# Squares of four channel tiles summed by TensorE, products without use, own first rows ahead of the key weight

## What was changed

For the first two pairs VectorE makes one addition per half (tiles 0 to 3 and 4 to 7), which leaves four channel tiles, and TensorE sums these four. Sixteen products without use (512 columns each, bfloat16, into a bank that is started afresh later) stand on TensorE's queue around the sums and the spread. ScalarE makes shift 0 and the high half of own h of channel tile 0 ahead of the rounding of the first key weight. GpSimd's scaling is cut in two parts of two channel tiles for each pair. The squares of the third pair are made in halves, the second behind the first copies of the values.

```diff
 def squares_done(n):
-    return 2 * (n + 1) if n < 2 else n + 3
+    return 2 * (n + 1) if n < 2 else n + 4
...
-SCALED = [slice(0, 1), slice(1, KT // 2), slice(KT // 2, KT)]
+SCALED = [slice(0, 1), slice(1, KT // 2), slice(KT // 2, 3 * KT // 4), slice(3 * KT // 4, KT)]
...
 # GpSimd
-for n in range(2):
-    x = xt[:, n, SCALED[2], :]
-    rows = rstd_wide[:, n * PT_:(n + 1) * PT_].unsqueeze(1).to_broadcast([P, KT // 2, PT_])
-    nc.gpsimd.tensor_tensor(x, x, rows, ALU.mult).then_inc(xr_ready, 1)
+for channels in SCALED[2:]:
+    for n in range(2):
+        x = xt[:, n, channels, :]
+        rows = rstd_wide[:, n * PT_:(n + 1) * PT_].unsqueeze(1).to_broadcast([P, KT // 4, PT_])
+        nc.gpsimd.tensor_tensor(x, x, rows, ALU.mult).then_inc(xr_ready, 1)
...
 # TensorE
 def first_token_sums(n):
-    pe.wait_ge(first_acc, n + 1)
-    for b in range(2):
-        o = ps[:, FIRST_STAT, 2 * n + b:2 * n + b + 1]
-        last = nc.tensor.matmul(o, squares_of_tile(n)[:, 0, b * P:(b + 1) * P], ones[:, 0:1], start=True, stop=True)
+    for half in range(2):
+        pe.wait_ge(first_acc, 2 * n + half + 1)
+        for k in range(half * KT // 2, half * KT // 2 + 2):
+            for b in range(2):
+                o = ps[:, FIRST_STAT, 2 * n + b:2 * n + b + 1]
+                last = nc.tensor.matmul(o, squares_of_tile(n)[:, k, b * P:(b + 1) * P], ones[:, 0:1],
+                                        start=(k == 0 and b == 0), stop=(half == 1 and k % 2 == 1 and b == 1))
     last.then_inc(stat_done, 1)
...
-for n in range(2):
-    first_token_sums(n)
+def unused_products(count):
+    for _ in range(count):
+        nc.tensor.matmul(ps[:, V_BANK, :], ident_b[:], win_mask[:], start=True, stop=True)
+
+first_token_sums(0)
+unused_products(6)
+first_token_sums(1)
+unused_products(4)
 first_spread()
+unused_products(6)
...
 # ScalarE
 gain_of(0)
 hi_unit(WV[0])
+shift_of(0)
+first_h_of(0, 0, (0,))
 hi_unit(WK[0])
-shift_of(0)
-first_h_of(0, 0)
-first_h_of(1, 0)
+first_h_of(1, 0, (0,))
+first_h_of(0, 0, (1,))
+first_h_of(1, 0, (1,))
...
-squares_of(2)
+third_squares(0)
 for b in range(2):
     first_v_hi_of(b)
+third_squares(1)
...
 # VectorE, for each half of pair n
     dv.wait_ge(sq_done, 2 * n + 1 + half)
-    step_(nc.vector.tensor_tensor(sq[:, k:k + 2, :], sq[:, k:k + 2, :], sq[:, k + 2:k + 4, :], ALU.add))
-    step_(nc.vector.tensor_tensor(sq[:, k, :], sq[:, k, :], sq[:, k + 1, :], ALU.add))
-nc.vector.tensor_tensor(sq[:, 0, :], sq[:, 0, :], sq[:, KT // 2, :], ALU.add).then_inc(first_acc, 1)
+    nc.vector.tensor_tensor(sq[:, k:k + 2, :], sq[:, k:k + 2, :], sq[:, k + 2:k + 4, :], ALU.add).then_inc(first_acc, 1)
```

More of the change, by code:

```diff
@@ L1481, in hi_unit, with third_squares @@
                     nc.scalar.activation(unit_parts(u)[0], raw_rows(u) if u in WK else raw_of(u), ACT.Copy).then_inc(unit_hi, 1)
+                def third_squares(half):
+                    if half == 0:
+                        act.wait_ge(third_x_begun, 16)
+                        act.wait_ge(stat_done, 1)
+                    else:
+                        act.wait_ge(x_loaded[0], 32)
+                    part = slice(half * KT // 2, (half + 1) * KT // 2)
+                    nc.scalar.activation(squares_of_tile(2)[:, part, :], xt[:, 0, part, :], ACT.Square).then_inc(sq_done, 1)
                 def squares_of(n):
                     act.wait_ge(x_loaded[n % 2], 16 * (n // 2 + 1))
[L1485 to L1490, removed]
+                    if n > 2:
                         act.wait_ge(rstd_ready, n - 1)
@@ L1507, in shift_of, with first_h_of @@
                     act.wait_ge(mod_ready, 2 * k + 2)
-                def first_h_of(n, k):
+                def first_h_of(n, k, parts=(0, 1)):
                     act.wait_ge(xr_ready, scaled_parts(n, k))
                     x = xt[:, n, k, :]
-                    nc.scalar.activation(h_of(n)[:, k, 0:PT_], x, ACT.Identity, scale=gain[:, k:k + 1], bias=shift[:, k:k + 1]).then_inc(h_hi if n else own_h_hi, 1)
-                    nc.scalar.activation(x, x, ACT.Identity, scale=gain[:, k:k + 1], bias=shift[:, k:k + 1]).then_inc(x_modulated[n], 1)
+                    if 0 in parts:
+                        nc.scalar.activation(h_of(n)[:, k, 0:PT_], x, ACT.Identity, scale=gain[:, k:k + 1], bias=shift[:, k:k + 1]).then_inc(h_hi if n else own_h_hi, 1)
+                    if 1 in parts:
+                        nc.scalar.activation(x, x, ACT.Identity, scale=gain[:, k:k + 1], bias=shift[:, k:k + 1]).then_inc(x_modulated[n], 1)
                 def h_hi_of(n, tiles):
```

## The program it belongs to

```python
def rms_norm(x, g):
    y = xf * lax.rsqrt(jnp.mean(xf * xf, axis=-1, keepdims=True) + NORM_EPS)
    return (y * g).astype(x.dtype)

ada = c @ w_ada[l] + b_ada[l]
shift, scale, gate = jnp.split(ada, 3, axis=-1)
h = rms_norm(x, g_norm[l]) * (1.0 + scale[:, None, :]) + shift[:, None, :]
proj = h @ w_in[l]
```

## Baseline

| what | value |
|---|---|
| median of three runs | 460.58 us |
| the profiled execution, its own time | 460.55 us |
| its span, slowest core | 458.8 us |
| TensorE products busy | 432.9 us (94%) |
| VectorE, ScalarE, GpSimd busy | 71%, 55%, 33% of the span |
| chain that ended last | TensorE 85%, VectorE 9%, DMA 3% |

### One profiled run, no edit

One profiled execution on the slowest core, in us unless ns is written; L12 is line 12 of the kernel. 1 busy time (PEld: TensorE's weight loads), 2 busy tenths in 40 slices (PEclk: granted clock), 3 DMA queues, 4 the chain that ended last, 5 costly groups with the idle time before them and its releaser, 6 DMA issues.

```text
span 458.8 us, 7813 instructions; the slowest of 8 cores (456.5 to 458.8 us)
## 1 busy us (share of the span) xinstructions
PE 432.9 (94%) x2806; PEld 383.3 (84%) x2810; DVE 327.0 (71%) x639; ACT 254.0 (55%) x468; POOL 151.1 (33%) x182
## 2 busy tenths in 40 slices
PE   3399999999999999999999999999999999999993
PEld 1289999999999999999877888888867777878882
DVE  2696347887878787854498855766688888847866
ACT  3569653342424242431764667776578878874631
POOL 3289831000000000020242415758546756364100
PEclk9999999999999999999999999999999999999998
DMA  7999684587966576434755453788985567937902
GB/s 203 323 331 341 201 266 96 141 232 201 285 170 213 142 226 184 91 96 91 231 183 151 137 185 127 187 264 271 271 285 208 189 226 256 339 102 245 300 3 92
DMA packets 48320, 92.77 MB, mean 202 GB/s; under 512 B 5317, under 2 KB 32389, under 8 KB 45062
## 3 DMA queue, kind: packets, MB, share of 16 engines
q1 hardware_dynamic: 48282, 92.27, 65.4%
HBM read 72.19 MB, written 20.07 MB: 201 GB/s over the span
## 4 chain that ended last, share of the span: by engine, by line
PE 85%; DVE 9%; DMA 3%; ACT 1%; issue 1%; DVEq 0%; SPq 0%; ACTq 0%
PE ps L1076 15%; PE ps L1078 15%; PE ps L1077 15%; PE ps L1112 5%; PE ps L1110 5%; PE ps L1111 5%; PE ps L1385 5%; DMA xt<-in_x_t 3%; PE ps L1367 3%; PE ps L1406 2%; PE ps L1368 2%; PE ps L1410 2%; PE ps L1140 2%; PE ps L1134 2%; PE ps L1128 1%; DVE part_max L2082 1%
## 5 line engine op out<-in xcount | busy, mean ns | idle before, releaser
L690 POOL TENSOR_TENSOR wd_lo<-raw,wd_hi 128x512 fp32r<-128x512 f32 (+2 forms) x29 | 44.0, 1517 | 189.0 <-ACT wd_hi L1478 178.1
L1076 PE MATMUL ps<-wd_hi,h_own 128*128 128x512 f32 (+1 forms) x144 | 56.3, 391 | 0.3 <-DVE wd_lo L690 0.3
L1078 PE MATMUL ps<-wd_hi,h_own 128*128 128x512 f32 (+1 forms) x144 | 54.9, 381 | 0.0
L1077 PE MATMUL ps<-wd_lo,h_own 128*128 128x512 f32 (+1 forms) x144 | 54.7, 380 | 0.0
L690 DVE TENSOR_TENSOR wd_lo<-raw,wd_hi 128x512 fp32r<-128x512 f32 (+1 forms) x46 | 37.1, 821 | 22.1 <-ACT wd_hi L1478 17.4
L1478 ACT ACTIVATE wd_hi<-raw 128x512 fp32r<-128x512 f32 x64 | 38.6, 628 | 20.3 <-PE ps L1078 17.9
L2089 DVE TENSOR_TENSOR h_own<-ps,h_own 128x512 fp32r<-128x512 f32 x48 | 31.6, 684 | 8.7 <-ACT h_own L1712 8.6
L1076 PE MATMUL ps<-wv_hi,h_odd 128*128 128x264 f32 (+1 forms) x128 | 36.2, 282 | 0.0
L1077 PE MATMUL ps<-wv_lo,h_odd 128*128 128x264 f32 (+1 forms) x128 | 36.1, 282 | 0.0
L1078 PE MATMUL ps<-wv_hi,h_odd 128*128 128x264 f32 (+1 forms) x128 | 36.1, 282 | 0.0
L1385 PEld LDWEIGHTS ps<-ident,p 128*128 128x128 f32 x224 | 27.0, 141 | 10.1 <-DVE h_own L2089 2.8
(11 more groups left out here) (321 smaller groups left out, 1333.7 us busy)
## 6 DMA issues: line engine op xcount, KB each, us to landing
raw<-in_w_units SPq DMA_DIRECT2D x52, 512.0 KB, 4.9
v_parts<-v_st SPq DMA_DIRECT2D x16, 512.0 KB, 4.3
kA<-k_parts SPq DMA_DIRECT2D x8, 1024.0 KB
v<-v_parts SPq DMA_DIRECT2D x8, 1024.0 KB, 7.0
xt<-in_x_t SPq DMA_DIRECT2D x7, 1024.0 KB, 7.9
ada_b<-in_ada_t SPq DMA_DIRECT2D x8, 512.0 KB, 17.0
k_parts<-k_hi SPq DMA_DIRECT2D x64, 64.0 KB, 2.5
k_parts<-k_lo SPq DMA_DIRECT2D x64, 64.0 KB, 2.4
```

Of the source, the lines that this page charges most:

```text
L690: engine.tensor_tensor(lo[:, cols], raw_of(u)[:, cols], f32(hi[:, cols]), ALU.subtract).then_inc(done, 1)
L1076: nc.tensor.matmul(o, hi, w_hi, start=begin, stop=False)
L1077: nc.tensor.matmul(o, hi, w_lo, start=False, stop=False)
L1078: return nc.tensor.matmul(o, lo, w_hi, start=False, stop=end)
```

## Expected

TensorE, 94% busy and never waiting after 28.45 us, bounds the kernel; only earlier entry pays. Earlier sums (0.6 to 1.1 us) plus h_odd's low half (up to 0.8) sum to 0.6 to 1.9 us: 459.4 us, range 458.2 to 461.2.

## On the chip

About level: a run takes 0.32% more time than it did.

The changed kernel took 462.0 us (median of seven runs, 461.49 to 462.6) against 460.7 us before (median of seven runs too; the ratio leaves out one slow run of 511.25 us): ratio 1.0032, 95% interval 1.0021 to 1.0042. It is slower by 0.3%, about 1.4 us.

What follows compares the result with a forecast made beforehand.

Steps and rivals of the forecast that it cites:

- The shorter additions save 1.1 us: VectorE's second-stage additions before the entry: with one addition per half the last ends near 16.3 us instead of 17.44.
- The products bring the fast clock level near 15.5 us: Sixteen products keep TensorE busy from about 10 us; second tile's sums end at 17.5 to 17.9 us instead of 18.5.
- Starting earlier, the low half of h_odd may escape GpSimd's scaling, up to 0.8 us: VectorE's last step before TensorE's entry: took 1.46 us beside GpSimd's scaling against 0.60 for the one before; gain up to 0.8.
- The key weight, rounded later, still meets TensorE in time: ScalarE's new order near the entry: the later rounding of the key weight should cost TensorE no wait; no size given.
- TensorE never waits after the entry, and what is won there is not lost soon after: After 28.45 us TensorE never waits, so only earlier arrival pays; the gain is kept, with 3.3 us of slack behind the loads.
- The slack of 3.3 us: Channel tile 6, behind the loads: own h starts at 47.93 us, its products at 51.28.
- The strongest way to the other side: TensorE stays slow, sums queue behind six products, end near 20.5 us; entry 1.5 to 2 us late, 462.2 us; slower 0.16.

## Looking back

### Why the prediction was wrong

The forecast was 459.4 us, 1.2 us faster; 462.0 us was measured, against 460.7 before.

The main cause of the outcome is TensorE's queue ahead of the second pair's sums. Of the first pair TensorE now sums four channel tiles in 3.55 us instead of one in 1.0, and six products without use follow, 2.5 us more. On the slowest core of the changed kernel the second pair's squares are added by 14.69 us, but the sums begin only at 17.02 and end at 20.43. Over the eight cores they end 7.67 us after ScalarE begins these squares, before 4.95. With the six products alone taken out it was 5.51 us and the kernel took 460.27 us; with the sums of one tile put back and all sixteen products kept, 5.00 us and 459.76 us (the kernel before, run beside these, took 460.41). Either edit alone takes the whole time back to that of the kernel before or just below it.

Point by point:

- *The shorter additions save 1.1 us.* They did (2.73 instead of 3.88 us from the start of the squares), and none of it arrived, because TensorE was busy when they were done.
- *The products bring the fast clock level near 15.5 us, so that the second sums take about 1 us behind the last addition and end 0.6 to 1.1 us earlier.* This is the step that failed, in two ways. The level did not come: on seven of eight cores the eight products took 3.41 us at the slow pace; only core 5 ran them in 1.93, which is 0.57 of that where the prediction took half. On the slowest core TensorE had been busy without a gap from 11.10 us and was still slow in the four products at 20.29. And the sum had no term for the queue: it priced the four products behind the last addition, but neither the first pair's eight (3.55 us) nor the six without use (2.5 us) ahead of them. Core 5 shows the queue by itself. Its sums were fast and ended 6.45 us after the squares began all the same, 1.5 us more than the 4.95 before. So the fast level alone would not have saved the forecast. Where a gain of 0.6 to 1.1 us was counted, the stage lost 2.72.
- *Starting earlier, the low half of h_odd may escape GpSimd's scaling, up to 0.8 us.* The size was about right, the reason was not. It took 0.41 us instead of 1.07 on the mean, and the stage from the end of the sums to TensorE's first value product of channel tile 1 took 10.64 us instead of 11.83. But it did not start earlier: GpSimd's scaling starts later, since GpSimd first waits for the key weight. On the slowest core of the kernel before the scaling began at 25.55 us, in two instructions of 2.57 us, the second at 28.1; the low half began at 26.94 and ended at 28.40. In the changed kernel's slowest core the scaling began at 29.14, behind the low half at 29.08, which took 0.41. The other cores show the same: in the kernel before the low half took 1.45 to 1.47 us on the five cores where it began 1.38 to 1.40 us behind the scaling, and 0.41 or 0.42 us on the three where it began 0.04 to 0.06 us ahead of it. On the slowest core the long one ended 0.3 us behind the end of GpSimd's first instruction. It comes first by only 0.04 to 0.06 us on each of the changed kernel's cores, which the prediction did not foresee and could not count on.
- *What that step was worth.* On five of the eight cores of the kernel before, and on all of the changed one, TensorE starts channel tile 1 1.58 to 1.60 us behind the end of this low half, which ended 9.9 to 10.6 us behind the sums before and 8.9 to 9.1 us after. On the other three cores of the kernel before the low half took 0.41 or 0.42 us already, and there TensorE's own late start held it back. On one of them, core 1, ScalarE waited 1.08 us for the key weight to land and made the high half of own h behind it, so that the first value product started 5.09 us behind the sums (16.45 to 21.54). With ScalarE's new order, the sums of one tile and no product without use it was 3.81 us (16.20 to 20.01). That kernel, without any of the products that were to bring the fast level, had the stage at 10.78 us and took 459.76 us, so the clock has little part in it.
- *The key weight, rounded later, still meets TensorE in time.* The weight did, but not what queues behind it on GpSimd. The low half of the second value weight ended so late that TensorE waited 0.75 us before channel tile 2, a wait for GpSimd that the kernel before has not; from tile 1 to tile 2 the mean went from 4.38 to 5.14 us. That gave back two thirds of the 1.19 us.
- *TensorE never waits after the entry, and what is won there is not lost soon after.* On the slowest core of the kernel before TensorE has four waits of 0.2 to 0.5 us behind the entry, a small error. The slack of 3.3 us was read from one engine, ScalarE, while GpSimd's was shorter: on the slowest core its low half of the second value weight was ready 2.1 us before TensorE took up channel tile 2. The loss at the entry did travel to the end: 1.63 us late at the third pair's rows, about 1.4 us in the whole time.
- *The strongest way to the other side* was named as it happened: slow sums queue behind the six products and end near 20.5 us, 462.2 us in all, with a chance of 0.16 for any slower outcome. That the slowest core's sums ended at 20.43 is partly luck. The 20.5 stood for a core on which the squares begin at 13.56 us, so it was 6.9 us behind them; this core began at 11.96 and took 8.47 us, and the mean of the cores was 7.67. The mechanism was right and its price up to the sums too low; what was gained behind the sums made up for that in the total.

The rows behind these points. GpSimd's scaling in the kernel before, slowest core (lengths in ns, first and last start in us):

```profile
L981 POOL TENSOR_TENSOR xt<-xt,rstd_kept_row x2: 2569/2570/2572, 25.5 to 28.1; 128x1024 f32<-128x1024 f32 x2
```

Core 1 of the kernel before, ScalarE and then TensorE:

```profile
19.61 1.06 ACT L1481 ACTIVATE wk_hi<-raw 128x1024 fp32r<-128x1024 f32 x1 [1.08 <-DMA raw<-in_w_units]
...
20.89 0.60 ACT L1513 ACTIVATE h_own<-xt,shift,gain 128x256 fp32r<-128x256 f32 x1
...
15.44 1.01 PE L1085 MATMUL ps<-ones_r,squares 128*128 128x1 f32 x4 [2.85 <-DVE squares L1812]
...
21.54 0.79 PE L1151 MATMUL ps<-wv_hi,h_own 128*128 128x512 f32 x1 [2.50 <-ACT h_own L1513]
```

Core 1 of the kernel with the sums of one tile and no product without use:

```profile
15.19 1.01 PE L1086 MATMUL ps<-ones_r,squares 128*128 128x1 f32 x4 [2.87 <-DVE squares L1829]
...
20.01 0.79 PE L1152 MATMUL ps<-wv_hi,h_own 128*128 128x512 f32 x1 [1.21 <-ACT h_own L1526]
```

Core 5 of the changed kernel, the one with fast second sums:

```profile
12.57 2.72 PE L1222 MATMUL ps<-win_mask,ident_b 128*128 128x512 bf16 x6
15.08 1.93 PE L1088 MATMUL ps<-ones_r,squares 128*128 128x1 f32 x16
```

### What to carry to other kernels

An engine that works off its queue in order has a budget between two waits: here TensorE took up the second sums at 17.02 us, 2.33 us after the addition they need had ended. Before putting filler (products without use) on it, add up what the queue holds between one event and the next at the *slow* clock level (here 3.41 us for eight products against 1.93 at the fast one). Ahead of the chain's own work filler is free only as far as that sum leaves room: the same six products cost 0.05 us where the sums ahead of them were short, and 2.16 us where these were long. Two additions to a queue don't simply add up: here 0.56 and 0.05 us alone made 2.72 together. Ask also what the filler brings: with the sums of one tile, the kernel took 459.76 us with all sixteen products and 459.76 us with none. And when one producer is moved back, follow the whole queue of each engine behind it to the next consumer; a gain of 1.2 us here lost 0.75 to a wait on a weight that the diff doesn't mention.

### What the runs showed of the hardware that was not expected

The same stretch of work ended at the slow pace on one core and at the fast one on another. On the changed kernel's slowest core TensorE worked from 11.10 to 20.29 us without a gap (eight products of one column in float32, six of 512 columns, eight of one column) and the four products that follow still took 1.87 us. On core 5 the same stretch began at 9.16 us, without a gap too; its last eight products, from 15.08 us on, took 1.93 us instead of 3.41, and the four behind them 1.02 us. The fast pace did not last there: the six products at 19.22 us took 2.77 us, as slow as the first six (2.72). In the kernel before the value and key products turned fast on the slowest core between 26.96 us (four took 1.06 us) and 28.45 (0.74), up to 6.1 us after the first of them at 22.32; on core 7 two value products at 23.46 us took 0.72 us, where two at the slow pace took 1.05 on core 0, and that was 3.6 us after the first at 19.84. In the kernel with the sums of one tile and all sixteen products, core 1 was busy from 12.19 us and ran the second group of four in 1.29 us instead of 1.87, at 16.26 us. What made the difference was not tried by itself.

The granted clock of the profile does not show this level in every stretch. The changed kernel's core 6, in stretches (start and end, length, busy us and number of instructions for TensorE, its weight loads, VectorE, ScalarE and GpSimd, granted clock, DMA share, GB/s):

```profile
12.00:15.00 3.00, 3.00 (x13) 2.17 (x13) 2.16 (x4) 1.50 (x2) 0.00 (x0) 1.00 0.97 324
15.00:18.00 3.00, 3.00 (x14) 2.36 (x12) 0.44 (x2) 0.00 (x0) 0.00 (x0) 1.00 0.95 299
18.00:21.00 3.00, 3.00 (x12) 1.83 (x11) 1.02 (x7) 0.99 (x3) 0.00 (x0) 1.00 0.97 330
```

The granted clock is 1.00 throughout, while the second pair's sums run from 16.15 to 19.56, eight products in 3.41 us, and core 5, which reads 1.00 up to 18.6 us too, shows 1.93 for the same eight. From 18.7 to 22.0 us core 5 reads 0.50, with six products of 512 columns in 2.77 us; the 2.72 us of the six at 12.57 stand beside a reading of 1.00. In these stretches the level has to be read from how long a group of one shape takes.
